# Sample attention's gathers: eight rows per partition in seven buffers against sixteen rows per partition in three

## The chip, the core and the metric

The kernel runs on one core of one Trainium2 chip. Its time is the device time of one execution in microseconds (us). A core has five engines, which run side by side and wait for each other through semaphores: PE (TensorE, matrix products and transposes; its weight loads are shown as PEld), DVE (VectorE), ACT (ScalarE), POOL (GpSimd) and SP (SyncE, which here only issues DMAs). POOL also issues the indirect DMAs (gathers) that this change is about.

## What is computed

One step of a two-layer decoder for a prompt of 512 tokens and for 8 samples of 4 new tokens each, with the same weights. Layer 0 is a convolution module and an MLP, layer 1 is latent attention (MLA) and an MLP. The change touches one part only, the samples' attention to their cache of 4096 past positions. The cache is in pages of 128 positions; a latent row has 256 floats and a rotary key has 64.

```python
def one(args):
    ql, qp, cn, kn, pages = args
    cp = cache_ckv[pages].reshape(-1, KV_LORA)        # 4096 x 256
    kp = cache_kpe[pages].reshape(-1, QK_ROPE_DIM)    # 4096 x 64
    s_past = (einsum('thl,pl->htp', ql, cp) + einsum('thr,pr->htp', qp, kp)) * ATTN_SCALE
    s_new = ...                                        # the 4 new positions, causal
    p = softmax(concatenate([s_past, s_new], -1))
    return einsum('htp,pl->thl', p[..., :n_past], cp) + einsum('hts,sl->thl', p[..., n_past:], cn)
```

## The kernel before

Each engine has one hand-written list of instructions, so the order of the code is the order of work on that engine; engines meet only at semaphores. Before the samples' attention stands the prompt's attention (loop over 8 heads), after it the output projection `w_o` and the second MLP.

The samples' attention works in 16 rounds (`NSC`), two for each sample. A round covers 2048 past positions, sixteen for each of the 128 partitions: 2 MB of latents and 0.5 MB of rotary keys. Before the change a gather brings eight positions per partition (`RPC = 8`), so a round is two chunks, and each chunk takes two DMAs, `nat` (latents, 1 MB, L621) and `kp` (rotary keys, 0.25 MB, L623): four per round, 64 in all. The chunks lie in a ring of seven buffers (`CB = 7`). A gather into a buffer in use waits until PE has finished the value products of the round that the buffer held (`ko_mm`, line 619): the first half of round i waits for round i-4, the second half for round i-3.

PE's loop over rounds, iteration i: `values(i-1)` (L1980, the products of probabilities with latents, the last reader of a buffer), `scores_s(i)` (L1928), `keys(i+1)` (L1888, forty transposes in ten groups of four: groups 0 to 3 and 5 to 8 of latents, 4 and 9 of rotary keys), and between the last of them `probs_turned(i)` (L1971). `keys` waits for the gathers that it reads: c_in for groups 0 and 5, r_in for groups 4 and 9. ACT copies the even places of the transposes from PSUM to `kt` (L911), DVE the odd ones (L1447).

The stretch where the prompt's attention ends and the rounds begin matters too. POOL's list there is: gathers 0 and 1 (behind the last head's query projection), a wait for `qa_mm` (L1868 on PE), gathers 2 and 3, three memsets, `low(U_WO)` and `low(U_WO + 1)` (L541, the low halves of two blocks of w_o), a wait for `pv_mm`, then all other gathers, then the rest of w_o. DVE's list in the same stretch: `ptl` (L1480), one copy to `kt` (L1447), `ml` (L1491), then for the new positions `sn` (L1533), its maximum (L1534) and `nmxn` (L1535), and then four copies to `kt` (L1447).

The indices of the gathers are made early, near 33 us, by POOL (L598 and L601, tile `rows`).

Of the kernel before, what the change touches and what calls it, by code (L numbers as in the profile page):

```python
# [15 lines left out]
F32 = mybir.dt.float32  # L16
F32R = mybir.dt.float32r
I32 = mybir.dt.int32
ALU = mybir.AluOpType
# [3 lines left out]
P = 128  # L23
D = 1024
DC = D // P
NP = 512
NB, NT = 8, 4
NS = NB * NT
T = NP + NS
# [17 lines left out]
ROPE = 64  # L47
QL, KL = 768, 256
QC, KC = QL // P, KL // P
PAST, PAGE = 4096, 128  # L50
PAGES = PAST // PAGE
RPC = 8
CK = P * RPC
CPS = PAST // CK
NCH = NB * CPS
CB = 7
ORDER = (0, 2, 1, 3, 4, 5, 7, 6, 8, 9)
SETS = 4
SK = CK // 2
NSC = NCH // 2  # L60
SPB = CPS // 2
FOLD_AT = SETS * SPB + 1
SMP_GAP = (DC * T - RPC * KL - RPC * ROPE - SK - SETS * P - 2 * P - 2 * NS - SETS * NS
           - 2 * SETS - SETS - 4 - 2 - 2 * (SETS + 1) * SPB - 3 - 4 * (SETS + 1) * SPB)
SCALE = float((P + ROPE) ** -0.5)
BIG, MASKED = 3.0e38, 1.0e35
# [4 lines left out]
VEC, at = {}, 0  # L71
# [7 lines left out]
CON, at = {}, 0  # L79
# [104 lines left out]
def decoder_program(nc, xT, hist, vecs, cons, rope_tab, rows0, page_table, cache_ckv, cache_kpe, w_pw1, w_pw2, w_up, w_down,  # L184
# [17 lines left out]
    with ExitStack() as ctx:  # L202
        def sb(name, shape, dt=F32, to=ctx):
            return to.enter_context(nc.sbuf_tensor(name, shape, dt))

        def sem(name):
            return ctx.enter_context(nc.semaphore(name))
# [13 lines left out]
        v_new = sb("v_new", [NS, KL])  # L221
        k_new = sb("k_new", [P, 3, NS])
        rows = sb("rows", [P, NB, CPS], I32)
        pt, r0 = sb("pt", [P, NB], I32), sb("r0", [P, CPS], I32)
        wuv = sb("wuv", [P, KC, NH, P])
        ps = ctx.enter_context(nc.psum_tensor("ps", [P, 8, 512], F32))
# [40 lines left out]
        att_mem.close()  # L267
        first_half.close()
        smp_mem = ExitStack()
        nat0, kp0 = sb("nat0", [P, RPC * KL], F32, smp_mem), sb("kp0", [P, RPC * ROPE], F32, smp_mem)  # L270
        ss = sb("ss", [P, SK], F32, smp_mem)
        pts = sb("pts", [P, SETS, P], F32, smp_mem)
        pn = sb("pn", [NS, 2, P], F32, smp_mem)
        sn = sb("sn", [P, 2, NS], F32, smp_mem)
# [2 lines left out]
        stn, nmxn = sb("stn", [P, 2, 2], F32, smp_mem), sb("nmxn", [P, 2], F32, smp_mem)  # L277
        e_g = sb("e_g", [NS, SETS + 1, SPB, 2], F32, smp_mem)
        e_m, e_d = sb("e_m", [NS, 3], F32, smp_mem), sb("e_d", [NS, SETS + 1, SPB], F32, smp_mem)
        e_w, e_t = sb("e_w", [NS, SETS + 1, SPB], F32, smp_mem), sb("e_t", [NS, SETS + 1, SPB], F32, smp_mem)  # L280
        wn = sb("wn", [NS, SETS + 1, SPB], F32, smp_mem)
        sb("gap", [P, SMP_GAP], F32, smp_mem)
        nat1, kp1 = sb("nat1", [P, RPC * KL], F32, smp_mem), sb("kp1", [P, RPC * ROPE], F32, smp_mem)
        nat = sb("nat", [P, CB - 3, RPC * KL], F32, smp_mem)
        kp = sb("kp", [P, CB - 3, RPC * ROPE], F32, smp_mem)
        kt = sb("kt", [P, 10, SK], F32, smp_mem)
        nat6, kp6 = sb("nat6", [P, RPC * KL], F32, smp_mem), sb("kp6", [P, RPC * ROPE], F32, smp_mem)
        oc = sb("oc", [P, SETS, KL], F32, smp_mem)
        onew = sb("onew", [P, 2, KL], F32, smp_mem)
        os_ = sb("os_", [P, KC, NH, NS], F32, smp_mem)  # L290
# [21 lines left out]
        dve_at, act_at, pool_at = sem("dve_at"), sem("act_at"), sem("pool_at")  # L312
# [20 lines left out]

        c_in = [sem(f"c_in{i}") for i in range(CB)]
        r_in = [sem(f"r_in{i}") for i in range(CB)]
        kt_mm, kt_act, kt_dve = sem("kt_mm"), sem("kt_act"), sem("kt_dve")
        ks_mm, ks_max, ks_exp = sem("ks_mm"), sem("ks_max"), sem("ks_exp")
        kp_mm, kp_out = sem("kp_mm"), sem("kp_out")
        ko_mm, ko_out = sem("ko_mm"), sem("ko_out")
# [20 lines left out]
        def mask_prompt(i):  # L360
            return con[:, CON["mask"] + 384 - P * i:CON["mask"] + 512]

        def latents(j):
            m = j % CB
            return nat[:, m - 2, :] if 2 <= m < CB - 1 else (nat0, nat1, nat6)[min(m, 2)][:, :]

        def rotaries(j):
            m = j % CB
            return kp[:, m - 2, :] if 2 <= m < CB - 1 else (kp0, kp1, kp6)[min(m, 2)][:, :]

        mask_new = con[:, CON["maskn"]:CON["maskn"] + 2 * NS].rearrange("p (a b) -> p a b", a=2)

# [35 lines left out]
        def keys_at(n):  # L408
            return ps[:, RING[n % 4], :]
# [125 lines left out]
        def _(pool):  # L535
            pf = nc.gpsimd

            def low(u):

                pool.wait_ge(w_hi, u + 1)  # L540
                pf.tensor_tensor(weight(wl, u), weight_raw(u), f32(weight(wh, u)), ALU.subtract).then_inc(w_lo, 1)  # L541
# [57 lines left out]
            pool.wait_ge(pool_at, CPS)  # L599
            for b in range(NB):  # L600
                pf.tensor_tensor(rows[:, b, :], rows[:, b, :], r0[:, :], ALU.add).then_inc(pool_at, 1)  # L601


            for c in range(DC):
# [7 lines left out]
            mlp(0)  # L612

            ck = cache_ckv.rearrange("n (s r) l -> (n s) (r l)", r=RPC)
            kk = cache_kpe.rearrange("n (s r) l -> (n s) (r l)", r=RPC)

            def gather(j):
                if j >= CB:
                    pool.wait_ge(ko_mm, 1 + (j - CB) // 2 + 1)
                at = rows[:, j // CPS, j % CPS:j % CPS + 1]  # L620
                pf.indirect_dma_start(latents(j), None, ck, bass.IndirectOffsetOnAxis(ap=at, axis=0)  # L621
                                      ).then_inc(c_in[j % CB], 16)
                pf.indirect_dma_start(rotaries(j), None, kk, bass.IndirectOffsetOnAxis(ap=at, axis=0)  # L623
                                      ).then_inc(r_in[j % CB], 16)

            for u in range(LD[0] + DC, U_WO):
                low(u)
                if u == UK[NH - 1]:

                    pool.wait_ge(pool_at, CPS + NB)  # L630
                    pool.wait_ge(mm, PROJ[NH - 1] + 1)
                    gather(0)
                    gather(1)

            pool.wait_ge(qa_mm, 1)
            gather(2)
            gather(3)
            pf.memset(fold_new[:, :, :], 0.0).then_inc(zeros, 1)
            pool.wait_ge(zeros, 3)
            pf.memset(e_g[:, SETS, :, 0], -BIG).then_inc(zeros, 1)  # L640
# [3 lines left out]
            low(U_WO)  # L644
            low(U_WO + 1)
            pool.wait_ge(pv_mm, NH)
            for j in range(4, NCH):
                gather(j)
            for u in range(U_WO + 2, ML[1]):
                low(u)  # L650
            mlp(1)
# [3 lines left out]
        def _(act):  # L655
# [250 lines left out]
            def keys(i, groups):  # L906
                if i >= NSC:
                    return
# [73 lines left out]
            keys(0, (8,))  # L982
            for i in range(NSC):
                keys(i + 1, (0,))
# [30 lines left out]
        def _(dve):  # L1015
# [426 lines left out]
            def keys(i, groups):  # L1442
                if i >= NSC:
                    return
# [91 lines left out]
            keys(0, (3, 5, 7, 9))  # L1536
            for i in range(NSC):
                if i > 0 and i != FOLD_AT:
# [16 lines left out]
            folds(NB - 1)  # L1555
            values_out(NSC - 1)
            dve.wait_ge(s_hi, 1)
# [23 lines left out]
        def _(pe):  # L1581
# [147 lines left out]
            for j in range(5):  # L1729
                at = slice(0, P) if j < 4 else slice(P - NS, P)  # L1730
                m = tf.matmul(RSTD[:, j * P:j * P + (P if j < 4 else NS)], rs[:, j:j + 1].to_broadcast([P, P]), ident[:, at],
                              start=True, stop=True)
# [138 lines left out]
            def keys(i, groups):  # L1871

                if i >= NSC:
                    return
                for o in groups:
                    g = ORDER[o]
                    j, k = 2 * i + g // 5, g % 5
                    if k == 0:
                        pe.wait_ge(c_in[j % CB], 16 * (j // CB + 1))
                    if k == 4:  # L1880
                        pe.wait_ge(r_in[j % CB], 16 * (j // CB + 1))
                    n = 10 * i + o
                    if n >= 4:
                        pe.wait_ge((kt_act, kt_dve)[n % 2], (n - 4) // 2 + 1)
                    for q in range(4):
                        a = (rotaries(j)[:, 2 * q * ROPE:2 * (q + 1) * ROPE] if k == 4 else
                             latents(j)[:, (2 * q + k // 2) * KL + (k % 2) * P:(2 * q + k // 2) * KL + (k % 2 + 1) * P])
                        m = tf.transpose(keys_at(n)[:, q * P:(q + 1) * P], a, ident)  # L1888
                    m.then_inc(kt_mm, 1)

# [5 lines left out]
            for c in range(KC):  # L1896
                m = tf.transpose(ps[0:NS, 5, c * P:(c + 1) * P], kv[:, c, NP:T], ident)
# [76 lines left out]
            def values(i):  # L1974
                pe.wait_ge(kp_out, i + 1)
                pe.wait_ge(ko_out, i + 1)
                for q in range(SETS):
                    for s in range(SETS):
                        r = 2 * q + s % 2
                        m = tf.matmul(ps[NS * s:NS * (s + 1), 6, 0:KL], pts[:, q, NS * s:NS * (s + 1)],  # L1980
                                      latents(2 * i + s // 2)[:, r * KL:(r + 1) * KL], start=(q == 0), stop=(q == SETS - 1))
                m.then_inc(ko_mm, 1)

            def out_first(u, ks):
# [46 lines left out]
            for h in range(NH):  # L2031
                for k in range(KC):
                    m = tf.matmul(ps[:, 5, h * NS:(h + 1) * NS], wuv[:, k, h, :], os_[:, k, h, :], start=(k == 0), stop=(k == KC - 1))
# [19 lines left out]
            for j in range(5):  # L2053
                at = slice(0, P) if j < 4 else slice(P - NS, P)
                m = tf.matmul(RSTD[:, j * P:j * P + (P if j < 4 else NS)], t0[:, 16 + j:17 + j].to_broadcast([P, P]), ident[:, at],
                              start=True, stop=True)
# [51 lines left out]
```

## Time and profile before

| | |
|---|---|
| median of 3 runs | 1409.68 us (1407.46 to 1410.14) |
| the profiled execution, its time | 1408.39 us |
| its span, first to last instruction | 1406.3 us |
| PE busy | 97% of the span |
| POOL busy | 52%, DVE 59%, ACT 44% |
| moved by POOL's gathers (q0) | 41.95 MB, 8.0% of 16 DMA engines' span |
| stretch of the 16 rounds | about 820 to 971 us |

All rows below come from the one profiled execution. Times within a row are microseconds from the start of the span. PE's matmuls are pipelined and overlap in the rows, so the distance between the starts of two groups is the time a group takes.

### The profile page before, as it was taken

The page shows a single profiled execution, that of the slowest core. Times are in us where ns is not written, and L with a number is a line of the kernel's source. Part 1 is how long each engine was busy: PE and PEld are TensorE (multiplying, and loading weights), DVE is VectorE, ACT ScalarE, POOL GpSimd, SP SyncE. Part 2 cuts the span into 40 slices and gives each one's busy share as a digit, 9 for nine tenths or more (in the row PEclk, how much of TensorE's full clock was granted, in tenths as well). Part 3 has the DMA queues.
Part 4 walks back from the last instruction along what each step waited for, and adds up shares of the span by engine and source line. Part 5 has one row for each costly group of instructions (what it writes and reads, how often), then busy time and mean ns, then how long its engine had stood idle before and what let it go on. Part 6 is the DMA issues. An engine that isn't in the chain of part 4 may idle for free.

```text
span 1406.3 us, 28640 instructions
## 1 busy us (share of the span) xinstructions
PE 1368.9 (97%) x12250; PEld 1273.7 (91%) x12250; DVE 829.8 (59%) x1247; ACT 612.6 (44%) x1044; POOL 728.7 (52%) x505
## 2 busy tenths in 40 slices
PE   6999989999999999999899999999999999999997
PEld 6778679999999999999899976767999999999997
DVE  6768866754545545577566556664585463545534
ACT  5223353644343444435666644442464344443432
POOL 3432204478788877333332253330447788888731
PEclk9999979999999999999999999999999999999998
DMA  9211202222223333422111387760222322222221
GB/s 227 64 39 54 94 1 90 91 90 90 91 91 94 104 103 109 177 77 84 34 46 53 107 312 280 297 252 14 74 78 95 110 95 91 91 90 91 90 91 64
DMA packets 123182, 148.67 MB, mean 106 GB/s; under 512 B 13553, under 2 KB 114161, under 8 KB 118833
## 3 DMA queue, kind: packets, MB, share of 16 engines
q1 hardware_dynamic: 115888, 104.90, 23.8%
q0 software_dynamic: 7168, 41.95, 8.0%
q8 instruction: 97, 1.59, 0.5%
q14 instruction: 29, 0.23, 0.1%
HBM read 142.81 MB, written 4.03 MB: 104 GB/s over the span
## 4 chain that ended last, share of the span: by engine, by line
PE 94%; DVE 3%; ACT 2%; issue 1%; DMA 0%; POOL 0%; DVEq 0%; SPq 0%; ACTq 0%
PE ps L1609 33%; PE ps L1756 20%; PE ps L1744 18%; PE ps L1888 5%; PE ps L1652 4%; PE ps L1928 3%; PE ps L1980 2%; ACT wh L678 1%; PE ps L1661 1%; PE ps L1673 1%; PE ps L1971 1%; PE ps L1989 0%; PE ps L1833 0%; DMA raw<-w_pw 0%; PE ps L1846 0%
## 5 line engine op out<-in xcount | busy, mean ns | idle before, releaser
L541 POOL TENSOR_TENSOR wl<-raw,wh 128x512 fp32r<-128x512 f32 (+2 forms) x252 | 440.3, 1749 | 441.3 <-ACT wh L678 441.1
L678 ACT ACTIVATE wh<-raw 128x512 fp32r<-128x512 f32 (+2 forms) x253 | 192.6, 763 | 375.6 <-PE ps L1609 204.4
L541 POOL TENSOR_TENSOR wl<-wuv,wh 128x512 fp32r<-128x512 f32 x104 | 135.4, 1314 | 78.0 <-ACT wh L678 78.0
L1609 PE MATMUL ps<-xh,wh 128*128 128x272 f32 x704 | 149.2, 293 | 14.4 <-DVE xl L1033 13.7
L1756 PE MATMUL ps<-mh,wl 128*128 128x272 f32 x768 | 158.6, 288 | 0.0
L1756 PE MATMUL ps<-mh,wh 128*128 128x272 f32 x768 | 158.6, 288 | 0.0
L1756 PE MATMUL ps<-ml,wh 128*128 128x272 f32 x768 | 158.3, 288 | 0.0
L1609 PE MATMUL ps<-xh,wl 128*128 128x272 f32 x704 | 145.6, 289 | 0.0
L1609 PE MATMUL ps<-xl,wh 128*128 128x272 f32 x704 | 145.4, 288 | 0.0
L1609 PEld LDWEIGHTS ps<-xh,wh 128*128 128x128 f32 x704 | 110.6, 190 | 25.6 <-POOL wl L541 11.9
L1756 PEld LDWEIGHTS ps<-ml,wh 128*128 128x128 f32 x768 | 120.3, 188 | 0.0
L1756 PEld LDWEIGHTS ps<-mh,wh 128*128 128x128 f32 x768 | 120.3, 188 | 0.0
L1756 PEld LDWEIGHTS ps<-mh,wl 128*128 128x128 f32 x768 | 120.0, 189 | 0.0
L678 ACT ACTIVATE wh<-wuv 128x512 fp32r<-128x512 f32 x104 | 65.4, 631 | 120.1 <-DVE wuv L1275 74.9
L1609 PE MATMUL ps<-mh,wh 128*128 128x272 f32 x544 | 112.7, 288 | 1.4 <-POOL wl L541 1.4
L1609 PE MATMUL ps<-mh,wl 128*128 128x272 f32 x544 | 112.2, 288 | 0.0
L1609 PE MATMUL ps<-ml,wh 128*128 128x272 f32 x544 | 112.0, 287 | 0.0
L1609 PEld LDWEIGHTS ps<-xl,wh 128*128 128x128 f32 x704 | 110.9, 189 | 0.0
L1744 PE MATMUL ps<-th,wl 128*128 128x272 f32 x384 | 110.8, 289 | 0.0
L1744 PE MATMUL ps<-tl,wh 128*128 128x272 f32 x384 | 110.6, 288 | 0.0
L1744 PE MATMUL ps<-th,wh 128*128 128x272 f32 x384 | 110.6, 288 | 0.0
L1609 PEld LDWEIGHTS ps<-xh,wl 128*128 128x128 f32 x704 | 110.4, 190 | 0.0
(316 smaller groups left out, 3053.8 us busy)
## 6 DMA issues: line engine op xcount, KB each, us to landing
raw<-w_up SPq DMA_DIRECT2D x32, 1024.0 KB, 5.4
raw<-w_down SPq DMA_DIRECT2D x32, 1024.0 KB, 5.0
raw<-w_pw SPq DMA_DIRECT2D x16, 512.0 KB, 5.3
raw<-w_pw SPq DMA_DIRECT2D x4, 1024.0 KB, 5.3
raw<-w_o SPq DMA_DIRECT2D x4, 1024.0 KB, 5.2
raw<-w_dq SPq DMA_DIRECT2D x3, 1024.0 KB, 5.5
raw<-w_uq SPq DMA_DIRECT2D x4, 768.0 KB, 4.3
x<-xT SPq DMA_DIRECT2D x4, 544.0 KB, 6.7
```

What stands on the lines that cost most here:

```text
L541: pf.tensor_tensor(weight(wl, u), weight_raw(u), f32(weight(wh, u)), ALU.subtract).then_inc(w_lo, 1)
L678: af.activation(weight(wh, u), weight_raw(u), ACT.Copy).then_inc(w_hi, 1)
L1609: m = tf.matmul(ps[:, bank_of(u) + bank, 0:width], w[:, k, :], a[:, k, part], start=(k == 0 and n == 0), stop=(k == nk - 1 and n == 2))
L1652: m = tf.matmul(ps[SB * j:SB * (j + 1), conv_bank(c) + i, :], diag[part, c % 2, s + j, :], ext[part, c, s + j:s + j + NP], start=(s == 0), ...
L1661: m = tf.matmul(ps[SB * i:SB * (i + 1), conv_bank(c), :], ident4, vst[:, i, :], start=True, stop=True)
L1673: m = tf.matmul(ps[:, 2 * (w_ % 2) + h, 0:HALF], weight(w, w_)[:, k, :], a[:, k, h * HALF:(h + 1) * HALF], start=(k == 0 and n == 0), stop ...
L1744: m = tf.matmul(factor_out(u, i), w[:, k, :], part(a, k), start=(k == 0 and n == 0), stop=(k == KH - 1 and n == 2))
L1756: m = tf.matmul(acc_of(u)[:, h, :], w[:, k, :], a[:, k0 + k, h * HALF:(h + 1) * HALF], start=(k0 == 0 and k == 0 and n == 0), stop=(k0 > 0 ...
L1888: m = tf.transpose(keys_at(n)[:, q * P:(q + 1) * P], a, ident)
L1928: m = tf.matmul(ps[NS * s:NS * (s + 1), 3 + i % 2, :], q, k, start=(c == 0), stop=(c == 2))
L1971: m = tf.transpose(ps[:, 5, q * P:(q + 1) * P], ss[:, q * P:(q + 1) * P], ident)
L1980: m = tf.matmul(ps[NS * s:NS * (s + 1), 6, 0:KL], pts[:, q, NS * s:NS * (s + 1)], latents(2 * i + s // 2)[:, r * KL:(r + 1) * KL], start=( ...
```

## The change

A gather now brings sixteen positions per partition (`RPC = 16`), so that one DMA of 2 MB brings a round's latents and one of 0.5 MB its rotary keys. The ring holds three buffers of a whole round (`CB = 3`, six chunks of the old size instead of seven). One of the three lies in two pieces of memory, `nat0` and `nat1`; rounds 0, 3, 6, 9, 12 and 15 use it, and their latents come as two DMAs of 1 MB, with indices of their own (`rows_half`), both counted on `c_in[0]`. All latents of a round are waited for before its first transpose, all rotary keys before group 4. Every gather of round i, from round 3 on, waits for the value products of round i-3. Gather 1 stands where gathers 2 and 3 stood, gather 2 behind the wait for `pv_mm`. The rotary buffers and the tile `ss` change their places.

```diff
-RPC = 8
+RPC = 16
-CB = 7
+CB = 3
-SK = CK // 2
-NSC = NCH // 2
-SPB = CPS // 2
+SK = CK // 4
+NSC = NCH
+SPB = CPS
...
+        def landed(i):
+            return (32 if i % CB == 0 else 16) * (i // CB + 1)
...
+            pool.wait_ge(pool_at, CPS + NB)
+            for e in range(2):
+                pf.tensor_scalar(rows_half[:, e, :, :], rows[:, :, :], 2.0, float(e), ALU.mult, ALU.add).then_inc(pool_at, 1)
...
-            def gather(j):
-                if j >= CB:
-                    pool.wait_ge(ko_mm, 1 + (j - CB) // 2 + 1)
-                at = rows[:, j // CPS, j % CPS:j % CPS + 1]
-                pf.indirect_dma_start(latents(j), None, ck, bass.IndirectOffsetOnAxis(ap=at, axis=0)
-                                      ).then_inc(c_in[j % CB], 16)
-                pf.indirect_dma_start(rotaries(j), None, kk, bass.IndirectOffsetOnAxis(ap=at, axis=0)
-                                      ).then_inc(r_in[j % CB], 16)
+            def gather(i):
+                if i >= CB:
+                    pool.wait_ge(ko_mm, i - CB + 2)
+                b, k = i // CPS, i % CPS
+                at = rows[:, b, k:k + 1]
+                if i % CB == 0:
+                    for e in range(2):
+                        pf.indirect_dma_start(latents(i, e), None, ck_half, bass.IndirectOffsetOnAxis(ap=rows_half[:, e, b, k:k + 1], axis=0)
+                                              ).then_inc(c_in[0], 16)
+                else:
+                    pf.indirect_dma_start(nat[:, i % CB - 1, :], None, ck, bass.IndirectOffsetOnAxis(ap=at, axis=0)
+                                          ).then_inc(c_in[i % CB], 16)
+                pf.indirect_dma_start((kp0, kp1, kp2)[i % CB][:, :], None, kk, bass.IndirectOffsetOnAxis(ap=at, axis=0)
+                                      ).then_inc(r_in[i % CB], 16)
...
                     gather(0)
-                    gather(1)
 
             pool.wait_ge(qa_mm, 1)
-            gather(2)
-            gather(3)
+            gather(1)
...
             pool.wait_ge(pv_mm, NH)
-            for j in range(4, NCH):
-                gather(j)
+            for i in range(2, NCH):
+                gather(i)
...
-                    j, k = 2 * i + g // 5, g % 5
-                    if k == 0:
-                        pe.wait_ge(c_in[j % CB], 16 * (j // CB + 1))
-                    if k == 4:
-                        pe.wait_ge(r_in[j % CB], 16 * (j // CB + 1))
+                    e, k = g // 5, g % 5
+                    if g == 0:
+                        pe.wait_ge(c_in[i % CB], landed(i))
+                    if g == 4:
+                        pe.wait_ge(r_in[i % CB], 16 * (i // CB + 1))
```

## Rows read from the trace of the kernel before

**Rows 1.** The page: busy time of each engine

```profile
PE 1368.9 (97%) x12250; PEld 1273.7 (91%) x12250; DVE 829.8 (59%) x1247; ACT 612.6 (44%) x1044; POOL 728.7 (52%) x505
```

**Rows 2.** Windows of one round each: time, busy PE, PEld, DVE, ACT, POOL, clock, DMA share, GB/s

```profile
876.92:886.31 9.39, 9.39 (x106) 6.50 (x100) 6.45 (x18) 4.25 (x9) 3.81 (x4) 1.00 0.78 289
...
829.96:963.10 133.14, 132.99 (x1427) 91.89 (x1422) 84.39 (x223) 58.44 (x122) 47.63 (x50) 1.00 0.68 250
```

**Rows 3.** POOL in order of time: start, duration, line, operation, [idle before and releaser]

```profile
926.08 0.95 POOL L621 DMA_INDIRECT nat<-cache_ckv,rows  x1 [4.67 <-PE ps L1980]
927.33 0.95 POOL L623 DMA_INDIRECT kp<-cache_kpe,rows  x1 [0.30 <-issue]
928.59 0.96 POOL L621 DMA_INDIRECT nat<-cache_ckv,rows  x1 [0.30 <-issue]
```

**Rows 4.** PE in order of time: the first transposes after that gather's release

```profile
937.68 1.97 PE L1888 MATMUL ps<-con,nat 128*128 128x128 f32 x16
939.48 0.60 PE L1888 MATMUL ps<-con,kp 128*128 128x128 f32 x4
```

**Rows 5.** Line 621's landing times, windows 926:927, 928:929.5, then the whole tile

```profile
DMA to landing us min/median/max: 7.2/7.2/7.2
...
DMA to landing us min/median/max: 8.1/8.1/8.1
...
DMA to landing us min/median/max: 5.5/6.4/10.0
```

**Rows 6.** DMA traffic, window 879.5 to 885.5: queue and share of 16 engines

```profile
DMA packets 367, 2.31 MB, mean 384 GB/s; under 512 B 43, under 2 KB 43, under 8 KB 130
```

**Rows 7.** POOL in order of time, where the rounds begin

```profile
806.93 0.95 POOL L621 DMA_INDIRECT nat<-cache_ckv,rows  x1 [7.46 <-PE ps L1868]
808.18 0.96 POOL L623 DMA_INDIRECT kp<-cache_kpe,rows  x1 [0.30 <-issue]
...
811.66 0.22 POOL L638 MEMSET fold_new<- 128x128 f32 x1
812.26 4.69 POOL L541 TENSOR_TENSOR wl<-raw,wh 128x1024 fp32r<-128x1024 f32 x2
...
822.16 0.95 POOL L621 DMA_INDIRECT nat<-cache_ckv,rows  x1 [0.30 <-issue]
```

**Rows 8.** The chain of waits, 814 to 820: start, duration, piece

```profile
815.32 1.66 DVE nmxn L1535
816.98 0.60 DVE kt L1447
...
817.63 0.66 PE ps L1888 x4
...
818.50 0.87 PE ps L1888 x8
819.38 2.71 PE ps L1928 x24
```

**Rows 9.** Two lines of DVE, each over the whole span: duration min/median/max

```profile
L1543 DVE TENSOR_SCALAR nmx<-st x16: 153/153/155, 822.9 to 966.7; 128x1 f32<-128x1 f32 x16
...
L1447 DVE COPY kt<-ps x80: 673/692/693, 810.6 to 961.5; 128x512 f32<-128x512 f32 x80
```

**Rows 10.** PE in order of time, ahead of its idle time there

```profile
815.74 1.04 PE L1888 MATMUL ps<-con,nat 128*128 128x128 f32 x8
817.63 0.66 PE L1888 MATMUL ps<-con,nat 128*128 128x128 f32 x4 [0.85 <-DVE kt L1447]
```

**Rows 11.** POOL in order of time, where the indices are made

```profile
32.78 1.44 POOL L598 TENSOR_SCALAR rows<-pt 128x8 int32<-128x8 int32 x4
34.30 1.25 POOL L601 TENSOR_TENSOR rows<-rows,r 128x4 int32<-128x4 int32 x8
36.95 2.39 POOL L541 TENSOR_TENSOR wl<-raw,wh 128x1024 fp32r<-128x1024 f32 x1
```

**Rows 12.** The chain of waits, 25 to 60: where PE takes up the next units

```profile
45.31 6.17 PE ps L1609 x48
```

More of the change, by code:

```diff
@@ L55 @@
 NCH = NB * CPS
-CB = 7
+CB = 3
 ORDER = (0, 2, 1, 3, 4, 5, 7, 6, 8, 9)
 SETS = 4
-SK = CK // 2
-NSC = NCH // 2
-SPB = CPS // 2
+SK = CK // 4
+NSC = NCH
+SPB = CPS
 FOLD_AT = SETS * SPB + 1
-SMP_GAP = (DC * T - RPC * KL - RPC * ROPE - SK - SETS * P - 2 * P - 2 * NS - SETS * NS
+SMP_GAP = (DC * T - RPC // 2 * KL - RPC * ROPE - SETS * P - 2 * P - 2 * NS - SETS * NS
            - 2 * SETS - SETS - 4 - 2 - 2 * (SETS + 1) * SPB - 3 - 4 * (SETS + 1) * SPB)
@@ L223, in decoder_program @@
         rows = sb("rows", [P, NB, CPS], I32)
+        rows_half = sb("rows_half", [P, 2, NB, CPS], I32)
         pt, r0 = sb("pt", [P, NB], I32), sb("r0", [P, CPS], I32)
@@ L269, in decoder_program @@
         smp_mem = ExitStack()
-        nat0, kp0 = sb("nat0", [P, RPC * KL], F32, smp_mem), sb("kp0", [P, RPC * ROPE], F32, smp_mem)
-        ss = sb("ss", [P, SK], F32, smp_mem)
+        nat0, kp0 = sb("nat0", [P, RPC // 2 * KL], F32, smp_mem), sb("kp0", [P, RPC * ROPE], F32, smp_mem)
         pts = sb("pts", [P, SETS, P], F32, smp_mem)
@@ L282, in decoder_program @@
         sb("gap", [P, SMP_GAP], F32, smp_mem)
-        nat1, kp1 = sb("nat1", [P, RPC * KL], F32, smp_mem), sb("kp1", [P, RPC * ROPE], F32, smp_mem)
-        nat = sb("nat", [P, CB - 3, RPC * KL], F32, smp_mem)
-        kp = sb("kp", [P, CB - 3, RPC * ROPE], F32, smp_mem)
+        nat1, kp1 = sb("nat1", [P, RPC // 2 * KL], F32, smp_mem), sb("kp1", [P, RPC * ROPE], F32, smp_mem)
+        nat = sb("nat", [P, CB - 1, RPC * KL], F32, smp_mem)
+        kp2 = sb("kp2", [P, RPC * ROPE], F32, smp_mem)
+        ss = sb("ss", [P, SK], F32, smp_mem)
         kt = sb("kt", [P, 10, SK], F32, smp_mem)
-        nat6, kp6 = sb("nat6", [P, RPC * KL], F32, smp_mem), sb("kp6", [P, RPC * ROPE], F32, smp_mem)
         oc = sb("oc", [P, SETS, KL], F32, smp_mem)
@@ L361, in mask_prompt, with latents, rotaries @@
             return con[:, CON["mask"] + 384 - P * i:CON["mask"] + 512]
[L363 to L369, printed above, removed]
+        HALF_ROWS = RPC // 2 * KL
+        def latents(i, e):
+            m = i % CB
+            return (nat0, nat1)[e][:, :] if m == 0 else nat[:, m - 1, e * HALF_ROWS:(e + 1) * HALF_ROWS]
+        def rotaries(i, e):
+            return (kp0, kp1, kp2)[i % CB][:, e * RPC // 2 * ROPE:(e + 1) * RPC // 2 * ROPE]
+        def landed(i):
+            return (32 if i % CB == 0 else 16) * (i // CB + 1)
         mask_new = con[:, CON["maskn"]:CON["maskn"] + 2 * NS].rearrange("p (a b) -> p a b", a=2)
@@ L614, in _ @@
             ck = cache_ckv.rearrange("n (s r) l -> (n s) (r l)", r=RPC)
+            ck_half = cache_ckv.rearrange("n (s r) l -> (n s) (r l)", r=RPC // 2)
             kk = cache_kpe.rearrange("n (s r) l -> (n s) (r l)", r=RPC)
-            def gather(j):
-                if j >= CB:
-                    pool.wait_ge(ko_mm, 1 + (j - CB) // 2 + 1)
-                at = rows[:, j // CPS, j % CPS:j % CPS + 1]
-                pf.indirect_dma_start(latents(j), None, ck, bass.IndirectOffsetOnAxis(ap=at, axis=0)
-                                      ).then_inc(c_in[j % CB], 16)
-                pf.indirect_dma_start(rotaries(j), None, kk, bass.IndirectOffsetOnAxis(ap=at, axis=0)
-                                      ).then_inc(r_in[j % CB], 16)
+            def gather(i):
[12 more added lines that the diff above has]
+                                      ).then_inc(r_in[i % CB], 16)
             for u in range(LD[0] + DC, U_WO):
@@ L628, in _ @@
                 if u == UK[NH - 1]:
-                    pool.wait_ge(pool_at, CPS + NB)
+                    pool.wait_ge(pool_at, CPS + NB + 2)
                     pool.wait_ge(mm, PROJ[NH - 1] + 1)
                     gather(0)
-                    gather(1)
             pool.wait_ge(qa_mm, 1)
-            gather(2)
-            gather(3)
+            gather(1)
             pf.memset(fold_new[:, :, :], 0.0).then_inc(zeros, 1)
@@ L1885, in keys @@
                     for q in range(4):
-                        a = (rotaries(j)[:, 2 * q * ROPE:2 * (q + 1) * ROPE] if k == 4 else
-                             latents(j)[:, (2 * q + k // 2) * KL + (k % 2) * P:(2 * q + k // 2) * KL + (k % 2 + 1) * P])
+                        a = (rotaries(i, e)[:, 2 * q * ROPE:2 * (q + 1) * ROPE] if k == 4 else
+                             latents(i, e)[:, (2 * q + k // 2) * KL + (k % 2) * P:(2 * q + k // 2) * KL + (k % 2 + 1) * P])
                         m = tf.transpose(keys_at(n)[:, q * P:(q + 1) * P], a, ident)
@@ L1980, in values @@
                         m = tf.matmul(ps[NS * s:NS * (s + 1), 6, 0:KL], pts[:, q, NS * s:NS * (s + 1)],
-                                      latents(2 * i + s // 2)[:, r * KL:(r + 1) * KL], start=(q == 0), stop=(q == SETS - 1))
+                                      latents(i, s // 2)[:, r * KL:(r + 1) * KL], start=(q == 0), stop=(q == SETS - 1))
                 m.then_inc(ko_mm, 1)
@@ L2082 @@
                            np.zeros((P, NP - P)), tri, new, np.tile(np.eye(SB), (P // SB, 1))], 1).astype(np.float32)
-    rows0 = ((np.arange(P) % 4) * 4)[:, None] + np.arange(CPS)[None, :]
+    rows0 = ((np.arange(P) % 4) * CPS)[:, None] + np.arange(CPS)[None, :]
     ins = dict(
```

## The prediction

> **What bounds the kernel now.** First the page: PE is busy for 97% of the span, so only what PE waits for can move the end [rows 1]. The change touches the samples' attention and the few instructions ahead of it, so next come the windows of one round each. A round takes 9.39 us, and PE is busy for all of it; over the fourteen rounds from 829.96 to 963.10 it is busy for 132.99 of 133.14 us, at the full clock, with POOL busy for 3.8 us of a round and the DMA engines for three quarters [rows 2]. The gathers are four POOL instructions a round and 289 GB/s, and none of it is late today. So the first question is not what the gathers cost, but how late they may become before PE sees it, and the second whether something ahead of the rounds moves with POOL's list.
>
> **The window for a gather.** The trace shows it in the first instruction of the group that values(10) releases: it starts at 926.08 [rows 3]. Today this is the second half of round 13. In the new kernel the whole of round 13 starts here, its latents first. Round 13's first transpose starts at 937.68 [rows 4], so the latents have 937.68 - 926.08 = 11.60 us from their issue. The rotary keys are read from 939.48, 13.40 us after the same point. The distance repeats in every round, as the period is constant [rows 2].
>
> How long will 2 MB take? Of this same group the first 1 MB landed 7.2 us after its issue, and the second, issued 928.59 - 926.08 = 2.51 us later, took 8.1 us, which is 10.6 us after the group's start, with 0.25 MB of rotary keys ahead of it [rows 3, 5]. That is an upper bound from rows for the same bytes: 10.6 of 11.6 us, 1.0 us to spare, and it is the latest of the thirteen groups that wait for PE. A value nearer to the mark: while gathers flow they move 384 GB/s [rows 6], so 1 MB (1.05 million bytes) more is 2.7 us, on top of the first one's 5.5 (the least of all) to 7.2 us [rows 5]: 8.2 to 9.9 us. I take 9, which leaves 2.6 us. The bound assumes that a row of 16 KB moves at the rate of two rows of 8 KB; no row here shows a 16 KB gather, so below I price its failure.
>
> The Trainium skill ("DMA: Bandwidth & Descriptors", section on the anatomy of a SWDGE DMA) fits such a DMA as 2.0 us plus bytes over 436e3; as an estimate from that page 2 MB take 6.8 us. The trace's 1 MB DMAs are slower than the 4.4 us that this fit gives them. By either number the window holds.
>
> **Part by part.**
>
> *The buffers.* The first half of a round was released by round i-4, now by i-3: it starts one round (9.39 us) later than before. Hidden while landing takes less than 11.60 us: 0. In the two-piece rounds (0, 3, 6, 9, 12, 15) the second 1 MB is issued 1.26 us after the first (the pitch of POOL's gathers, [rows 3]) and the rotary keys at 2.51 us. The bound of 10.6 us above had exactly that later issue time for its last megabyte, so it covers them too; the rotary keys have 13.4 us.
>
> *The gathers removed.* 64 become 38 (16 rotary, 10 of 2 MB, 12 of 1 MB). At 1.26 us each POOL is freed of some 33 us, and none of it is on PE's path in the rounds: 0. The last release comes at values(12), as before, and the third DMA of round 15 ends 1.26 us later than today's last; the next weight block has no data for POOL at that time, so 0.
>
> *The waits removed on PE.* Two of four per round. I see no idle time at them in rows 2; PE is busy for 9.39 of 9.39 us. 0, at most the 0.15 us of idle in rows 2's long window.
>
> *The first gathers.* Gather 0 loses one DMA of four and lands long before 808; gather 1 is released by `qa_mm` at 806.93 and is read only after 819.38, gather 2 some 9.4 us after that [rows 7, 8]. All fast enough by the same 10.6 us. 0.
>
> *What moves up on POOL.* This is the one place where I expect PE's time to change. After `qa_mm` POOL issues two DMAs instead of four: it is done at 808.18 + 0.96 = 809.14, where today the first memset starts at 811.66 [rows 7]. So the memsets and the two `low` instructions (L541, 4.69 us together) start 2.52 us earlier, at 809.74 rather than 812.26, and end at 814.43 rather than 816.95. Now the chain of waits: from 815.32 it runs through `nmxn`, a DVE instruction on 128x2 elements that takes 1.66 us, then the copy to `kt`, then PE at 817.63 after 0.85 us of idle [rows 8, 10]. Sixteen instructions of the same kind and nearly the same size (L1543) take 0.153 to 0.155 us [rows 9]. The long one ends at 816.98, 0.03 us after POOL's two `low` instructions. I read it as DVE held by POOL until these were done. With them over at 814.43, `nmxn` should take 0.15 us: DVE is 1.66 - 0.15 = 1.51 us earlier and the copy starts at 815.47.
>
> PE can't use all of that. Its two groups before the wait start at 815.74 and are eight transposes; eight such transposes take PE 0.87 us in the chain at 818.50 [rows 8], so it is free at 816.61. The group that waited starts there instead of at 817.63: 1.02 us. What is late next? The copy would be there at 815.47 + 0.60 = 816.07, 0.5 us ahead, and ACT's exponentials, which `nmxn` also releases, move up by 1.5 us with it. So the gain is bounded by PE's own order, -1.02 us, and everything after it on PE moves up.
>
> The Trainium skill ("SBUF — State Buffer", section "Who interferes with whom") says that DVE and GpSimd share one pair of ports under an exclusive lock, which a tensor_scalar can need, and that the second to come blocks until the first is done. By that rule the trace agrees: 1.66 us against 0.15.
>
> *The new index instructions.* Two tensor_scalar of 128x16 and a wait are new, two of four L598 go. L598's four take 1.44 us and L601's eight 1.25 us [rows 11]: two in and two out, at most 0.5 us later in sum. Behind them on POOL is `low` at 36.95 to 39.34, and PE takes up its next weights at 45.31 [rows 11, 12]. 6 us of cover: 0.
>
> **The sum.** On the profiled execution: 1408.39 - 1.0 = 1407.4 us. This execution is 1.3 us under the median of the runs shown, so against the median: 1409.68 - 1.02 = 1408.7 us.
>
> **Rivals.**
>
> *Landing over 11.6 us* (the one that ends slower). If a gather with 16 KB rows lands x us after the window closes, PE stalls before the keys of round 3. Round 4's gather had been issued before that stall, so it gains x and is in time; round 5 is late again. Every second round of 3 to 15, seven in all, so 7x. It decides from 11.6 us on; it beats the 1.0 us gain and the 2.8 us of measurement from x = 0.54, a landing of 12.1 us. For: 2 MB in 128 rows is untried here, and the old ring had one more half round. Against: 10.6 us as the latest in the present trace. If a second megabyte cost as much as a first one (7.2 us), landing would be 14.4 us, x = 2.8, and the time 1408.7 + 19.6 = 1428; a milder x = 1 gives 1415.7. Chance 0.10.
>
> *The 1.0 us isn't gained*: 1409.7. Either the POOL DMA issues, which now stand where the `low` instructions stood (gather 2, from 814.6), hold `nmxn` as well, or the `low` instructions, moved to 809.74, hold something else, namely the copy at 810.58 (first of L1447) and with it `ml`, on which PE waits. Against the first: L1543's first starts at 822.9, inside the DMA issue that starts at 822.16 and takes 0.95 us, and is as short as all others [rows 7, 9]. Against the second: no copy of eighty takes over 0.693 us [rows 9], but none of them ran beside a POOL tensor instruction for long, so the trace doesn't settle it; held until 814.43 it would cost about 1 us, what the other step brings. Chance 0.15.
>
> The skill's rule speaks for a short copy (its page "VectorE: DVE Perf Modes", section "Mode 2×_2P", says that a source in PSUM has only one read port and can't enter the two-port mode); no run yet shows it here.
>
> *More than I see*: the removed waits and DMA issues shorten each round after all. The rounds' idle time is 0.15 us in fourteen, so this needs PE's busy time itself to shrink. The keys' pace gives a bound: if each of the two waits removed were worth 0.1 us in all sixteen rounds, 3.2 us, the time would be 1405.5. Chance 0.04.
>
> **Chances and range.** A measurement of this kernel can tell about 0.2%, 2.8 us, from no change. The forecast (chance 0.71) and the lost microsecond (0.15) lie within: 0.86, less a little for the spread of the runs (2.7 us among three): 0.84. Slower 0.11, faster 0.05. The likeliest is 1408.7 us. The range takes both of the near cases, the spread of 1.4 us on either side, and the mild end of a late landing (x up to 0.3, 2 us): 1406.5 to 1411.8.
>
> **What would show it.** Right: rounds of 9.39 us with PE busy throughout; `nmxn` at 0.15 us and no idle time in front of the transposes near 816.6; `low(U_WO)` at 809.7; landings of 2 MB of 8 to 10.6 us. Wrong: idle time before L1888 put down to a DMA, in every second round; a DVE instruction over 1 us between 809 and 816. The prediction falls if 16 KB rows move slower than two of 8 KB, or if something away from this part shifts by over 3 us.

## The result and the profile after

The changed kernel takes 1412.55 us (median of 27 runs, 1409.48 to 1416.37) against 1409.49 us (27 runs, 1406.61 to 1411.89). The ratio is 1.0025, interval [1.0017, 1.0033], so it is 3.5 us slower, and the forecast of 1408.7 us, range 1406.5 to 1411.8, was wrong. The profiled execution of the changed kernel took 1411.54 us.

Its page, for [rows 1]: the span, the busy times, and the gathers' queue.

```profile
span 1409.4 us, 28582 instructions
...
PE 1372.1 (97%) x12250; PEld 1276.6 (91%) x12250; DVE 829.2 (59%) x1247; ACT 612.2 (43%) x1044; POOL 702.8 (50%) x479
...
q0 software_dynamic: 5472, 41.95, 7.8%
```

POOL has less to do and PE's share is what it was, in a longer span. In the rounds, the part that the change is about, nothing is later. The window row of fourteen rounds, for [rows 2] (us of the window, then busy time of PE, PEld, DVE, ACT and POOL, clock, DMA share, GB/s):

```profile
832.52:965.00 132.48, 132.33 (x1414) 91.51 (x1410) 83.87 (x221) 58.36 (x122) 29.28 (x31) 1.00 0.69 259
```

PE is idle for 0.15 us of 132.48, as before. From the first scores matmul of round 0 to the last one of round 15 (by their starts, L1928 before), all fourteen profiled executions of this study take 146.01 to 146.04 us.

From issue to landing, first the 2 MB gathers (L636, ten), then the 1 MB ones (L633, twelve), for [rows 5]:

```profile
DMA to landing us min/median/max: 8.0/8.5/10.2
...
DMA to landing us min/median/max: 5.4/6.8/7.9
```

The longer time is in a part that the diff doesn't name. Here is the chain of waits over the end of the second MLP, with matmuls of 272 columns back to back (each multiplies a weight tile by half a row of an activation tile, which PE streams past the weights). First the kernel before, then the changed one (start, duration, matmuls in the piece):

```profile
1253.76 10.52 PE ps L1744 x84
1264.27 12.03 PE ps L1756 x96
...
1343.96 47.80 PE ps L1609 x384
```

```profile
1257.40 10.55 PE ps L1757 x84
1267.95 12.03 PE ps L1769 x96
...
1347.72 48.24 PE ps L1622 x384
```

The last 384 matmuls take 48.24 us for 47.80: 125.6 ns each, where they took 124.5. They are the same instructions on the same shapes, with no wait in either kernel. The 96 of the row above take 12.03 in both. The 384 read `mh2` and `ml2`, the 96 read `mh` and `ml`. Units on `xh` and `xl` near 772 show it too (before, then changed):

```profile
770.40 9.03 PE ps L1609 x72
```

```profile
776.24 9.12 PE ps L1622 x72
```

So the question was what the activation tiles `xh`, `xl`, `mh2` and `ml2` have in common that `mh` and `ml` have not. In the kernel's list of tiles they stand behind `rows`, and `mh` and `ml` ahead of it. The tiles lie one behind another, each rounded up to 32 bytes of a partition. Before, `rows` takes 128 bytes, `pt` 32, `r0` 16 and so 32: 192. After, `rows` 64, `rows_half` 128, `pt` 32, `r0` 8 and so 32: 256. Everything behind moved by 64 bytes. `xh` began 96 bytes past a multiple of 128, and begins 32 past one; I call this number a tile's place. `mh` stays at place 0.

### The profile page after: what moved, and what is told of

Same layout as the page of the kernel before. It is cut to its first block, busy times and chain, and to the rows that moved or that the text cites. A ratio compares the mean times of both kernels' runs of the same rounds, so it can differ in the third digit from the quotient of the medians.

```text
span 1409.4 us, 28582 instructions
## 1 busy us (share of the span) xinstructions
PE 1372.1 (97%) x12250; PEld 1276.6 (91%) x12250; DVE 829.2 (59%) x1247; ACT 612.2 (43%) x1044; POOL 702.8 (50%) x479
## 4 chain that ended last, share of the span: by engine, by line
PE 94%; DVE 3%; ACT 1%; issue 1%; DMA 1%; POOL 0%; SPq 0%; DVEq 0%; ACTq 0%
PE ps L1622 33%; PE ps L1769 21%; PE ps L1757 18%; PE ps L1901 5%; PE ps L1665 4%; PE ps L1941 3%; PE ps L1993 2%; PE ps L1674 1%; ACT wh L691 1%; DMA x<-xT 1%; PE ps L1686 1%; PE ps L1984 1%; PE ps L1726 0%; PE ps L2002 0%; PE ps L1846 0%
```

## The experiments

The theory: the time comes from the places of `xh`, `xl`, `mh2`, `ml2`, and the gathers cost nothing. The rivals: it comes from the new order of POOL's work or the new ring; or it comes from the place of some other tile; or two builds of one kernel differ by this much anyway. A third rival is the clock: the granted clock of a whole run is 0.984 to 0.991, because PE is at its lower level for some stretches of each, and these differ from run to run. Ratios are to the kernel before, timed beside each set; e2 rests on 5 runs, e12 on 9, the others on 11 or 12. "Stages" is a sum worked out from the traces: the time between the same matmuls, less that of the profiled execution of the kernel before, over seven stretches at full clock (before's 25 to 158, 212 to 600 in two, 690 to 790, 819 to 963, 990 to 1390 in two). It leaves out the stretches in which the granted clock fell in some executions.

| kernel | place of xh, mh | ratio | interval | in us | stages |
|---|---|---|---|---|---|
| changed | 32, 0 | 1.0025 | [1.0017, 1.0033] | +3.5 | +4.3 |
| e1, before again | 96, 0 | 1.0004 | [0.9994, 1.0013] | +0.6 | 0.0 |
| e2, before, 64 bytes | 32, 0 | 1.0037 | [1.0024, 1.0050] | +5.2 | +4.4 |
| e3, changed again | 32, 0 | 1.0022 | [1.0013, 1.0032] | +3.1 | +4.3 |
| e4, changed, old places | 96, 0 | 0.9998 | [0.9988, 1.0008] | -0.3 | 0.0 |
| e5, before, 32 bytes | 0, 0 | 1.0033 | [1.0021, 1.0045] | +4.7 | +3.2 |
| e6, changed, 64 bytes more | 96, 0 | 1.0000 | [0.9990, 1.0010] | 0.0 | +0.5 |
| e7, before, convolution's tiles | 96, 0 | 1.0004 | [0.9995, 1.0013] | +0.6 | 0.0 |
| e8, e4 with a `low` early | 96, 0 | 0.9989 | [0.9977, 1.0002] | -1.6 | 0.0 |
| e9, before, 96 bytes | 64, 0 | 1.0018 | [1.0004, 1.0032] | +2.5 | +2.5 |
| e10, e8 with mh moved | 96, 96 | 0.9976 | [0.9966, 0.9987] | -3.4 | -1.7 |
| e11, before with mh moved | 96, 96 | 0.9976 | [0.9966, 0.9986] | -3.4 | -1.7 |
| e12, e4 with mh moved | 96, 96 | 0.9966 | [0.9953, 0.9979] | -4.8 | -1.7 |

### Both kernels at both places: e1 to e4

e1 is the kernel before, unchanged. e2 is the kernel before with one unused tile:

```diff
+        sb("pad", [P, 16])
         wuv = sb("wuv", [P, KC, NH, P])
```

e3 is the changed kernel, unchanged. e4 is the changed kernel with its tiles at the places of before; `rows_half` goes behind the prompt attention's last tile:

```diff
-        rows_half = sb("rows_half", [P, 2, NB, CPS], I32)
+        sb("pad", [P, 16])
         wuv = sb("wuv", [P, KC, NH, P])
@@ behind ptl @@
+        rows_half = sb("rows_half", [P, 2, NB, CPS], I32, att_mem)
```

> The kernel before, unchanged: a null comparison, and a second profile of it. Ratio 1.000 within 0.001. The theory that the added time is lost to more and longer stretches at a granted TensorE clock of 1.2 GHz expects the mean clock of its single runs to be higher than that of the changed kernel (0.984 to 0.991 there); the theory that the added time is lost at a full clock expects the same clocks in both.

> The kernel before, with an unused tile of 64 bytes ahead of wuv, so that every tile from wuv on lies where the changed kernel has it; nothing else differs. The theory that the place of the tiles in memory costs the time expects about 1412.5 us, ratio 1.0025. The theory that gathers or POOL's order cost it expects 1409.5, ratio 1.000 within 0.001.

> The changed kernel, unchanged, on the same chip as the others: ratio 1.0025, 1412.5 us, and a second profile of it. If its first profile is typical, the time is added in part ahead of 800 us, before the first gather of the cache.

> The changed kernel with the index tile rows_half moved to the free end of the memory and a pad, so that wuv and every tile behind it up to the attention's own lie where the kernel before has them. Place of the tiles as the cause: 1409.5 or less, ratio 1.000. Gathers, POOL's order or the index instructions as the cause: 1412.5, ratio 1.0025.

Measured: 1409.95, 1413.63, 1412.70 and 1408.72 us beside 1409.52. Sixty-four bytes that nobody reads make the kernel before slower by all that the change costs, and the changed kernel without this shift is as fast as the kernel before. Two builds of one kernel don't differ by it. Nor is it the clock: the single runs have a mean granted clock of 0.987 in e1 and in e3, and at equal clocks the changed kernel is still the longer one. At 0.986 the median is 1410.2 us for the kernel before (17 runs, e1 and those beside it) and 1413.1 for e3 (5 runs); at 0.988 it is 1407.3 (15 runs) and 1410.8 (one run). The chain of waits of e2 and of e4, the same units as above:

```profile
774.92 9.12 PE ps L1610 x72
```

```profile
773.02 9.03 PE ps L1623 x72
```

### Which tiles, and what period: e5 to e7 and e9

e5 and e9 are e2 with `[P, 8]` and `[P, 24]` in place of `[P, 16]`: 32 and 96 bytes. e6 is the changed kernel with `sb("pad", [P, 16])` ahead of `wuv`, so 128 bytes beyond before in all. e7 leaves `xh` to `ml2` where they are, and moves the convolution's tiles alone by 64 bytes (the sample attention's tiles aren't moved either):

```diff
         conv_mem = ExitStack()
+        sb("pad", [P, 16], F32, conv_mem)
         ext = sb("ext", [P, DC, HIST + NP], F32, conv_mem)
```

> The kernel before with a pad of 32 bytes ahead of wuv in place of 64. In the kernel before, xh starts at 121056, which is 96 bytes past a multiple of 128; moved by 64 it stands 32 past one, moved by 32 right on one. If what counts is how PE's streams lie against lines of 64 or 128 bytes, this is another case again and may be the best of the three, down to 1406; if any move costs, 1413, ratio 1.003; if the 64 bytes' cost was something else than the place, 1409.5.

> The changed kernel with another 64 bytes ahead of wuv, so that every tile from wuv to the attention's own lies 128 bytes from its place in the kernel before. If the cost of a place repeats every 128 bytes, the loss is gone: ratio 1.000, about 1409, the mean distance between matmuls on xh and xl back from 125.66 to 124.5 ns. If any move costs, or it repeats at 256 bytes and up, 1412 to 1413.

> The kernel before with 64 bytes of pad ahead of the convolution's own tiles alone (ext, exs, v, diag, vst and the rest up to tap); xh, xl, th, tl, mh2 and ml2 stay. In the two traces of moved tiles PE takes 0.5 us more near 178 us, and 1 to 1.5 us more in each of the two MLPs. If both come from the place of the operands of each matmul, this one shows the 0.5 us and little of the convolution's share, and nothing after 200 us: ratio 1.000 to 1.001. If the layer norm's stretch near 180 us holds the most of the loss, 1.002.

> The fourth place: the kernel before with 96 bytes of pad ahead of wuv, so xh and the tiles behind it start 64 bytes past a multiple of 128. The places at 96, 32 and 0 past it gave mean distances of 124.51, 125.66 and 125.25 ns between matmuls on xh and xl, and ratios of 1.000, 1.0037 and 1.0033. If the place alone sets it, this one lies between or beside these values, a time of 1408 to 1414 us, and the rounds stay at 143.86 us from 819 to 963.

Measured: 1412.99, 1409.00 and 1410.26 us beside 1409.45, and 1410.53 beside 1409.80. 128 bytes of shift cost nothing that the ratio shows and 0.5 us by the stages (e6), 32, 64 and 96 each cost something, and the convolution's tiles cost nothing. The last 384 matmuls of e5, e6 and e9:

```profile
1343.27 48.02 PE ps L1610 x384
```

```profile
1344.11 47.80 PE ps L1623 x384
```

```profile
1349.48 48.23 PE ps L1610 x384
```

Divided by 384 that is 125.1 ns at place 0, 124.5 at 96 and 125.6 at 64, beside 125.6 at 32. For the units on `xh` and `xl` in the first 160 us, the mean distance between two starts is 124.5 ns at place 96, 125.3 at 0, 125.2 at 64 and 125.7 at 32; kernels with the same place agree to 0.12 ns. The place doesn't fix one number for every unit, though. The 72 matmuls near 772 take 9.03 us at place 96 and 9.12 at 32 (above), and at 0 (e5) and at 64 (e9):

```profile
771.25 9.08 PE ps L1610 x72
```

```profile
777.62 9.15 PE ps L1610 x72
```

At 64 these are the slowest of the four, though the first 160 us are not. So place 96, which before happened to have for them, is the best of the four in all three parts, and place 0, at which `mh` lies, isn't; the order of the other three isn't fixed.

The padding of e2 moves more than these four tiles: `th` and `tl`, which the MLPs stream as well, and `wuv` lie behind it too. By the starts in the traces of before and e2, in unbroken runs the mean distance grows by 0.9 ns for 2830 matmuls on `xh` and `xl` (with their like-named successors of the second layer), by 0.4 ns for 4050 on `mh`, `ml`, `mh2` and `ml2` together, and by 0.3 ns for 1080 on `th` and `tl`: 2.5, 1.7 and 0.3 us, in sum 4.5 beside the stages' 4.4. Nothing is left over for a tile that PE doesn't stream there.

### mh and ml at the good place: e8, e10, e11, e12

e8 is e4 with the first of the two `low` instructions right behind gather 0, so that one, not two, stands ahead of the rounds. It asks for the microsecond that the forecast saw in `nmxn` (DVE's instruction ahead of the rounds, which waited for POOL):

```diff
                     gather(0)
+            low(U_WO)
...
-            low(U_WO)
             low(U_WO + 1)
```

e10 adds to e8 two unused tiles, which move `mh` and `ml` by 96 bytes and all that follows by 128. e11 has the same two lines in the kernel before, e12 in e4:

```diff
         x = sb("x", [P, DC, T])
+        sb("pad1", [P, 24])
         mh, ml = sb("mh", [P, DC, T], F32R), sb("ml", [P, DC, T], F32R)
+        sb("pad2", [P, 8])
         raw = sb("raw", [P, 2, DC * 2 * P])
```

> The changed kernel at the old places (as in the run before this batch, 1408.7 us), with the first of POOL's two low instructions on w_o issued right behind gather 0, where POOL waits for qa_mm anyway; the second stays. The theory that nmxn is held while such an instruction runs, and that in the changed kernel DVE comes to it in the middle of the second, expects nmxn at 0.15 us in place of 1.56 and PE's 0.76 us of idle time there gone: 1408, 0.7 us less than without the edit, within the measurement. If the lock theory is wrong, nmxn stays at 1.5 us.

> The changed kernel at the old places with one low instruction early (as e8), and with 96 bytes of pad ahead of mh and ml and 32 behind them: mh and ml, which always lay on a multiple of 128 and show 125.27 ns between their matmuls, come to the place of the best case (96 past it, 124.45 ns), all else moves by exactly 128. By the theory of places some 2400 matmuls on mh and ml gain 0.8 ns each, 1.9 us: 1406 us, ratio 0.9975 against the kernel before. If moving mh and ml does nothing, 1408.

> The kernel before with the pads of the run before (96 bytes ahead of mh and ml, 32 behind) and nothing else: what the place gives without the change. By the theory of places 1.9 us less than the kernel before: 1407.7, ratio 0.9987. Its distance to the run with the change is what the new ring and the earlier low instruction give together; if the places were all, this one is 1406.3 as well.

> The changed kernel at the best places, with both low instructions where the change has them. If nmxn again waits for the second of them (1.5 us), PE idles 0.7 us ahead of the rounds and the time is 1407.0, 0.7 us over the run with one of them early; against the kernel before at the same places (1407.7) the ring and its shorter list on POOL give 0.7 us. If the early low is worth nothing: 1406.3.

Measured: 1407.82 us beside 1409.45, 1406.30 beside 1409.80, and 1406.24 and 1404.51 beside 1409.48. e12's matmuls on `mh` and `ml`, then on `mh2` and `ml2`:

```profile
1261.74 11.95 PE ps L1772 x96
...
1341.11 47.82 PE ps L1625 x384
```

The 96 that took 12.02 to 12.03 us in every kernel with `mh` at place 0 take 11.95 here. The same kind of cost was in the kernel before all along, and two unused tiles take out 1.7 us of it by the stages: e11 is faster than before by 3.4 us, e12 by 4.8. Beyond these 1.7 us I can't assign the gain; the stretches with a lower clock, which the stages leave out, differ from one execution to the next. e12 is faster than both kernels of the case; against e11, which shares its places, it is ahead by 1.4 us with overlapping intervals. e8's early `low` is not shown to be worth anything: e10, which has it, isn't faster than e12, which hasn't.

## Why the prediction was wrong

**The window, the landings, the rounds: right.** The forecast put the landing of 2 MB at 8.2 to 9.9 us, bound 10.6, against a window of 11.60. The ten took 8.0 to 10.2 us with a median of 8.5, and PE's idle time in the fourteen rounds is 0.15 us as in [rows 2]. Sixteen positions per row in one DMA move at the rate of two DMAs of eight. "The buffers", "the gathers removed", "the waits removed on PE" and "the first gathers" were each put at 0; the 146.02 us from the first scores matmul to the last, within 0.02 in every kernel, show them together, and no wait of PE for a gather stands in the chain at 811 to 822, where the rounds begin. The late landing, the one rival that ended slower, didn't happen: the time did come out slower, but not by that mechanism.

**The step that failed is "The new index instructions", put at 0.** It counted the two tensor_scalar and their 6 us of cover, and those are indeed free: POOL makes all the indices between 32.38 and 35.29 us, and PE waits for nothing there that it didn't wait for before. It didn't count the tile that they write. `rows_half`, 128 bytes in the part of the list that lives throughout, with `rows` and `r0` smaller, moves everything behind it by 64 bytes. The stages put that at 4.3 us, and e2, which does this alone, measured 5.2 us, 3.4 to 7.0 by its interval. The forecast took the untouched matmuls, 97% of a kernel that PE bounds [rows 1], to be untouched in time as well. The prediction's last sentence named "something away from this part" as a way to fall, without a price; the price needed the four tile sizes and one look at what stands behind them.

**"What moves up on POOL", put at -1.02 us, was mis-sized.** It moved POOL's list up and left DVE's arrival at `nmxn` where it was. The changed kernel in the same place, first the chain of waits, then POOL and PE in order of time, for [rows 7, 8, 10]:

```profile
817.98 1.56 DVE nmxn L1548
819.53 0.60 DVE kt L1460
...
820.18 0.66 PE ps L1901 x4
```

```profile
812.04 0.94 POOL L636 DMA_INDIRECT nat<-cache_ckv,rows  x1 [7.92 <-PE ps L1881]
...
814.83 4.68 POOL L546 TENSOR_TENSOR wl<-raw,wh 128x1024 fp32r<-128x1024 f32 x2
```

```profile
820.18 0.66 PE L1901 MATMUL ps<-con,nat 128*128 128x128 f32 x4 [0.76 <-DVE kt L1460]
```

PE's idle time there is 0.76 us for 0.85, so in this execution the term was worth 0.09 us. `nmxn` still takes 1.56 us, and still ends as POOL's `low` instructions do: 817.98 + 1.56 = 819.54, against 814.83 + 4.68 = 819.51. POOL's list did become shorter, by the forecast's 2.5 us: from its gather behind `qa_mm` to the first `low` it is 814.83 - 812.04 = 2.79 us, before 812.26 - 806.93 = 5.33 [rows 7]. But DVE came sooner as well. From the same gather to `nmxn` it is 817.98 - 812.04 = 5.94 us, before 815.32 - 806.93 = 8.39. The window rows of 800 to 820, before and changed, say why:

```profile
800.00:820.00 20.00, 19.04 (x133) 17.85 (x135) 11.64 (x26) 8.90 (x24) 11.19 (x12) 0.83 0.62 231
```

```profile
800.00:820.00 20.00, 18.42 (x138) 17.01 (x136) 12.75 (x29) 10.84 (x27) 10.35 (x11) 1.00 0.66 251
```

Before, the granted clock was at its lower level, 1.2 GHz, for part of this stretch (0.83 in the mean), and in this execution of the changed kernel it was at 2.4 GHz throughout. In the trace of before it is at 1.2 GHz from 804.8 to 811.6, so for 4.7 us behind that gather; at half the clock this costs PE an estimated 2.3 us. In the changed kernel DVE came 8.39 - 5.94 = 2.45 us sooner against POOL, and the collision was back. What PE did just before doesn't tell the two apart: from 790 to 800 it was busy for 9.10 of 10 us before, where the clock then fell, and for 9.84 in both executions of the changed kernel, where it fell in one (e3, at 810.3) and not in the other. The microsecond depended on one execution's clock. In e3, the same kernel once more, the clock's mean there was 0.91, and `nmxn` comes 0.08 us after the end of the second `low` (POOL's row starts at 813.57 and holds both in 4.70 us):

```profile
818.35 0.17 DVE L1548 TENSOR_SCALAR nmxn<-stn 128x2 f32<-128x2 f32 x1
```

and with one `low` moved away for good, in e8, it takes 0.17 us again, well clear of POOL's last `low` (809.88 to 812.25):

```profile
815.53 0.17 DVE L1549 TENSOR_SCALAR nmxn<-stn 128x2 f32<-128x2 f32 x1
```

So the reading of 1.66 us as a wait for POOL stands. Over all fourteen executions, `nmxn` takes 1.52 to 1.66 us where it starts 3.06 to 3.19 us after the pair of `low` instructions (five executions: before, e1, changed, e4, e6), and 0.17 to 0.25 us where it starts 2.13 to 2.28 us after it, at the seam of the two (e2, e5, e7, e9, e11), or after the end (e3, e8, e10, e12). The clock goes with it: over 800 to 820 its mean is 0.83 in before and e1, which waited, and 0.91 in the five other executions of that kernel and its variants, which didn't; of the changed kernel's with both `low` instructions late, it is 1.00 in the three that waited and 0.91 in the two that didn't. The rule of the Trainium skill that the forecast cited ("SBUF — State Buffer", section "Who interferes with whom") agrees with these durations. What the whole change is worth can be read only from kernels at the same places: e4 against e1 is 0.9998 against 1.0004, e3 against e2 1.0022 against 1.0037, e12 against e11 0.9966 against 0.9976. That is 0.8, 2.1 and 1.4 us in favour of the change, and none of them is clear of its intervals. They don't confirm the forecast's 1.0 us, although they lie near it: in the profiled executions `nmxn` waits in both of e1 and e4 and in neither kernel of the other two pairs, so its wait isn't what these pairs differ in. The change without its side effect is worth about a microsecond or nothing.

The rival "the 1.0 us isn't gained" came true in the profiled execution, but by neither of the ways that it named. POOL's DMA issues don't hold `nmxn`: in e8 it runs from 815.53 to 815.70 inside the issue of 815.15 to 816.09 and takes 0.17 us. The `low` instructions don't hold the copy: in e8 one runs inside the `low` of 809.88 to 812.25 in 0.69 us, as long as any.

```profile
810.74 0.69 DVE L1461 COPY kt<-ps 128x512 f32<-128x512 f32 x1 [0.63 <-PE ps L1902]
```

What was left out was when DVE arrives.

**The range and the chances.** Slower had 0.11, nearly all of it for the late landing. The range was put together from the two near cases, the spread and "the mild end of a late landing", and none of these is the case that happened; 1412.55 lies 0.75 us above it. The starting point, 1409.68 us, by contrast, held: 1409.49 over 27 runs.

**Open.** Why the place matters isn't settled. The tile's rows are 2176 bytes, a multiple of 128, but a matmul reads half a row, 1088 bytes, so in every kernel the two halves alternate between a place and the place 64 bytes on: places 96 and 32 use the same two starts, in the other order, and still differ by 1.1 ns for each matmul. A rule about one operand's start alone doesn't give that. The starts in the traces say so too. The last 384 matmuls come in sixes: both halves of `mh2` with the weights `wh`, both of `ml2` with `wh`, both of `mh2` with `wl`. The distances from these six to the next matmul are, in the mean:

| | `mh2`, `wh` | | `ml2`, `wh` | | `mh2`, `wl` | |
|---|---|---|---|---|---|---|
| half | first | second | first | second | first | second |
| before, ns | 125.1 | 124.9 | 124.2 | 122.9 | 124.1 | 125.4 |
| changed, ns | 125.1 | 127.3 | 125.9 | 124.6 | 125.6 | 125.1 |

e2 and e3 repeat the lower row to 0.1 ns. The first half of `mh2` costs nothing more with `wh` and 1.5 ns more with `wl`. The cost sits with some of the six and not with others, and no run here varied their order or moved the weight tiles by other than 128 bytes. Open too is the difference between ratio and stages for e5, e10, e11 and e12 (1.5 to 3 us; in e5 the three longest runs, 1415 to 1417 us, are the three with the lowest clock, 0.984), and whether the change alters how often the clock is low near 805: from 800 to 820 it was at the higher level throughout in three of the seven executions of the changed kernel and its variants (changed, e4, e6), and in none of the seven of the kernel before and its variants, which is too few.

## What to carry over

A new or resized tile is a change to every tile that stands behind it in the list. Add up the sizes, rounded as the allocator rounds them, and see whether the operands that a PE-bound kernel streams change their place modulo 128 bytes; if they do, compare the two kernels with the places held equal before you say what the edit costs. When a fully busy PE loses 1% in a part that nobody touched, look at the distance between matmul starts there and not at waits, and try the places of the large operands on purpose: two unused tiles of 128 bytes in all were worth more here than the change. A gain read from one collision in one execution is worth no more than the arrival times that make it; ask what the clock did just before.

## What was not expected of the hardware

- The time of a 128x272 matmul in an unbroken run depends on where its streamed operand's tile begins: 124.5 ns at 96 bytes past a multiple of 128, 125.0 to 125.3 at 0, 125.2 to 126.0 at 64 (e9, in different stretches), 125.6 to 125.7 at 32. A shift by 128 bytes brings the old value back (47.80 us for 384 in before and in e6).
- The granted clock is at its lower level in all fourteen profiled executions for 14 to 24 us between 178 and 206 us and at the very end, but in other places only in some: near 676 in six, between 803 and 817 in eleven, near 978 in seven. Between before and changed, the one near 805 goes with a shift of DVE against POOL by 2.45 us.
- In five executions the DVE instruction `nmxn` came 0.06 to 0.22 us before the first of two `low` instructions of some 2.35 us each ended, with the second directly behind, and took 0.17 to 0.25 us: it didn't wait for the second. Where it came 0.7 to 0.9 us into the second, it ended 0.02 to 0.03 us after it.
- An indirect DMA takes POOL 0.94 to 0.97 us to issue with rows of 2, 4, 8 and 16 KB alike (one, the changed kernel's first, took 1.16). The 2 MB of the widest land in a median of 8.5 us. Of the 1 MB ones of half the width, issued two by two, the first lands in 5.4 to 6.1 us and the second in 7.6 to 7.9.
